# An expert loop rotated by half a block: the down projection of block j-1 between the row transposes and the SwiGLU transposes of block j

## The diff under test

The loops of TensorE, ScalarE, GpSimd and SyncE are cut into pieces and put together again with the down projection of block j-1 (and what follows it: the copy out of PSUM, the scatter and the reload of the down weights) moved behind the row transposes of block j. The first and last blocks are peeled off these loops. VectorE keeps its order, except that the copy of the scatter's indices, with its wait for the earlier scatter, moves from the head of the block to behind the split of the rows. The trip count that the loops read is one lower.

```diff
 # TensorE
-            with pe.Fori(0, turns) as i:
-                for b in range(2):
-                    pe.wait_ge(xt_copied, 4 * i + 2 * b + 2)
-                    pe.wait_ge(gu_split, 2 * GU_PARTS * i + GU_PARTS * b + GU_PARTS)
...
-                    frames_of_block(b, 2 * i + b + 3, 2 * i + b + 2)
-                    rows_transposed(1 - b, 16 * i + 16 + 16 * b, 4 * i + 2 * b + 1)
-                    pe.wait_ge(h_ready, 2 * i + b + 1)
...
+            def gate_up(b, i):
+                pe.wait_ge(xt_copied, 4 * i + 2 * b + 2)
+                pe.wait_ge(gu_split, 2 * GU_PARTS * i + GU_PARTS * b + GU_PARTS)
...
+            gate_up(0, 0)
+            next_block(0, 0)
+            hidden_transposed(0, 0)
+            with pe.Fori(0, last_turn) as i:
+                gate_up(1, i)
+                next_block(1, i)
+                down(0, i)
+                hidden_transposed(1, i)
+                gate_up(0, i + 1)
+                next_block(0, i + 1)
+                down(1, i)
+                hidden_transposed(0, i + 1)
+            gate_up(1, last_turn)
+            next_block(1, last_turn)
+            down(0, last_turn)
+            hidden_transposed(1, last_turn)
+            down(1, last_turn)
 # ScalarE
+            activated(0, 0)
+            with act.Fori(0, last_turn) as i:
+                activated(1, i)
+                output_rows(0, i)
+                activated(0, i + 1)
+                output_rows(1, i)
 # GpSimd
+            gather_next(0, 0)
+            with pool.Fori(0, last_turn) as i:
+                scatter_rows(0, i)
+                gather_next(1, i)
+                scatter_rows(1, i)
+                gather_next(0, i + 1)
 # SyncE
+            reload_gate_up(0, 0)
+            with sp.Fori(0, last_turn) as i:
+                reload_gate_up(1, i)
+                reload_down(0, i)
+                reload_gate_up(0, i + 1)
+                reload_down(1, i)
 # VectorE
                 for b in range(2):
                     dve.wait_ge(idx_ready, 2 * i + b + 1)
-                    dve.wait_ge(scattered, 32 * i + 16 * b + 16)
-                    nc.vector.tensor_copy(idx_now[:, b:b + 1], idx_new[:, b:b + 1])
...
                     split_rows(1 - b, 4 * i + 2 * b + 2)
+                    dve.wait_ge(scattered, 32 * i + 16 * b + 16)
+                    nc.vector.tensor_copy(idx_now[:, b:b + 1], idx_new[:, b:b + 1])
                     dve.wait_ge(idx_full, 2 * i + b + 3)
                     frames(b, i)
                     split_weights(1 - b, 2 * GU_PARTS * i + GU_PARTS * (b + 1), range(V_SPLIT, GU_PARTS))
```

More of the change, by code:

```diff
@@ L472, in build @@
         GU_PARTS = 4
-        A_SPLIT, V_SPLIT = 4, 3
+        V_SPLIT = 3
         MAX_TURNS = (MAX_BLOCKS + 1) // 2
+        MIN_TURNS = S * TOP_K // EXP_BLOCK // 2
         block = ctx.enter_context(nc.Block())
@@ L606, in _ @@
                 load_expert_down(e, b)
-            turns = sp.value_load(table[0:1, TURNS:TURNS + 1], min_val=1, max_val=MAX_TURNS)
-            with sp.Fori(0, turns) as i:
-                for b in range(2):
[L610 to L624, removed]
@@ L625, in _, with reload_gate_up @@
-            for b in range(2):
-                sp.wait_ge(gu_loaded[b], 32 * turns + 32)
-                sp.wait_ge(wd_loaded[b], 16 * turns + 16)
+            last_turn = sp.value_load(table[0:1, TURNS:TURNS + 1], min_val=MIN_TURNS - 1, max_val=MAX_TURNS - 1)
+            def reload_gate_up(b, i):
+                e = sp.value_load(table[0:1, bass.ds(i + 1 + STREAM1 * b, 1)], min_val=0, max_val=N_EXP - 1)
+                fresh = sp.value_load(table[0:1, bass.ds(i + FRESH + STREAM1 * b, 1)], min_val=0, max_val=1)
+                sp.wait_ge(gu_split, 2 * GU_PARTS * i + GU_PARTS * (b + 1))
+                sp.sem_inc(sp_pace, 1)
+                with sp.If(fresh == 1):
+                    load_expert(e, b)
+                with sp.If(fresh == 0):
+                    sp.sem_inc(gu_loaded[b], 32)
@@ new lines, in reload_down @@
+            def reload_down(b, i):
+                e = sp.value_load(table[0:1, bass.ds(i + 1 + STREAM1 * b, 1)], min_val=0, max_val=N_EXP - 1)
+                fresh = sp.value_load(table[0:1, bass.ds(i + FRESH + STREAM1 * b, 1)], min_val=0, max_val=1)
+                sp.wait_ge(y_full, 2 * i + b + 1)
+                sp.sem_inc(sp_pace, 1)
+                with sp.If(fresh == 1):
+                    load_expert_down(e, b)
+                with sp.If(fresh == 0):
+                    sp.sem_inc(wd_loaded[b], 16)
@@ new lines, in _ @@
+            reload_gate_up(0, 0)
[4 more added lines that the diff above has]
+                reload_down(1, i)
+            reload_gate_up(1, last_turn)
+            reload_down(0, last_turn)
+            sp.wait_ge(gu_loaded[0], 32 * last_turn + 64)
+            sp.sem_inc(sp_pace, 1)
+            sp.wait_ge(gu_loaded[1], 32 * last_turn + 64)
+            sp.sem_inc(sp_pace, 1)
@@ L629, in _ @@
+            sp.wait_ge(wd_loaded[0], 16 * last_turn + 32)
+            sp.sem_inc(sp_pace, 1)
+            sp.wait_ge(wd_loaded[1], 16 * last_turn + 16)
+            sp.sem_inc(sp_pace, 1)
             load_gb("ln3_g", "ln3_b")
-            sp.wait_ge(scattered, 32 * turns + 32)
-            sp.wait_ge(gu_split, 2 * GU_PARTS * turns + GU_PARTS)
+            sp.wait_ge(scattered, 32 * last_turn + 64)
+            sp.sem_inc(sp_pace, 1)
+            sp.wait_ge(gu_split, 2 * GU_PARTS * last_turn + 3 * GU_PARTS)
@@ L744, in _ @@
             pool.wait_ge(acc_stored, 16 * NT)
[L745 to L758, removed]
@@ L759, in _, with gather_next, scatter_rows @@
-            pool.wait_ge(scattered, 32 * turns + 32)
+            last_turn = pool.value_load(table[0:1, TURNS:TURNS + 1], min_val=MIN_TURNS - 1, max_val=MAX_TURNS - 1)
+            def gather_next(b, i):
+                pool.wait_ge(idx_ready, 2 * i + b + 3)
+                pool.sem_inc(pool_pace, 1)
+                pool.wait_ge(xt_full, 4 * i + 2 * b + 2)
+                pool.sem_inc(pool_pace, 1)
+                gather(b, None)
+            def scatter_rows(b, i):
+                pool.wait_ge(scattered, 32 * i + 16 * b + 32)
+                pool.sem_inc(pool_pace, 1)
+                pool.wait_ge(y_ready, 2 * i + b + 2)
+                pool.sem_inc(pool_pace, 1)
+                pool.indirect_dma_start(acc[:, :], bass.IndirectOffsetOnAxis(ap=idx_now[:, b:b + 1], axis=0),
+                                        y_exp[:, b, :], None, compute_op=ALU.add).then_inc(scattered, 16)
@@ L760, in _ @@
+            gather_next(0, 0)
[4 more added lines that the diff above has]
+                gather_next(0, i + 1)
+            scatter_rows(0, last_turn)
+            gather_next(1, last_turn)
+            scatter_rows(1, last_turn)
+            pool.wait_ge(scattered, 32 * last_turn + 64)
             pool.sem_inc(pool_pace, 1)
             for b in range(2):
-                pool.wait_ge(gathered[b], 16 * turns + 16)
+                pool.wait_ge(gathered[b], 16 * last_turn + 32)
@@ L1136, in _ @@
             rows_transposed(0, 16, None)
-            turns = pe.value_load(table[0:1, TURNS:TURNS + 1], min_val=1, max_val=MAX_TURNS)
-            with pe.Fori(0, turns) as i:
-                for b in range(2):
-                    pe.wait_ge(xt_copied, 4 * i + 2 * b + 2)
-                    pe.wait_ge(gu_split, 2 * GU_PARTS * i + GU_PARTS * b + GU_PARTS)
[L1143 to L1148, removed]
-                    frames_of_block(b, 2 * i + b + 3, 2 * i + b + 2)
-                    rows_transposed(1 - b, 16 * i + 16 + 16 * b, 4 * i + 2 * b + 1)
-                    pe.wait_ge(h_ready, 2 * i + b + 1)
-                    for k in range(2):
[L1153 to L1164, removed]
@@ new lines, in gate_up @@
+            def gate_up(b, i):
+                pe.wait_ge(xt_copied, 4 * i + 2 * b + 2)
+                pe.wait_ge(gu_split, 2 * GU_PARTS * i + GU_PARTS * b + GU_PARTS)
+                for k in range(KD):
+                    for n, (x, w) in enumerate(((xgT_hi, gu_hi), (xgT_hi, gu_lo), (xgT_lo, gu_hi))):
+                        mm = nc.tensor.matmul(wide[0][:, HALF * b:HALF * b + HALF], x[:, b, k, :],
+                                              w[b][:, k, :], start=(k == 0 and n == 0),
+                                              stop=(k == KD - 1 and n == 2))
+                mm.then_inc(gu_full, 1)
@@ new lines, in hidden_transposed, with down @@
+            def hidden_transposed(b, i):
+                pe.wait_ge(h_ready, 2 * i + b + 1)
+                for k in range(2):
+                    mm = nc.tensor.transpose(obank[:, 256 * b + P * k:256 * b + P * k + P],
+                                             h_exp[:, b, P * k:P * k + P], ident[:, :])
+                mm.then_inc(ht_full, 1)
+            def down(b, i):
+                pe.wait_ge(ht_copied, 2 * i + b + 1)
+                pe.wait_ge(wd_loaded[b], 16 * i + 16)
+                pe.wait_ge(y_ready, 2 * i + b + 1)
+                for c in range(2):
```

(37 more changed lines are left out.)

## The program it belongs to

```python
def expert_block(args):
    rows, g, e = args
    xb = x_pad[rows]
    hb = jax.nn.silu(xb @ wg[e]) * (xb @ wu[e])
    return (hb @ wd[e]) * g[:, None]
...
routed = jnp.zeros((t + 1, d), h.dtype).at[buf_tok].add(yb.reshape(npad, d))[:t]
```

## Baseline

| what | before |
|---|---|
| time, median of 3 runs | 2250.78 us (2245.94 to 2252.3) |
| span of the profiled execution | 2270.3 us |
| PE, DVE, ACT busy over the span | 87%, 54%, 35% |
| chain that ended last, by engine | PE 59%, DMA 17%, DVE 10%, ACT 5% |
| stretch 1350 to 1500 us: PE busy, granted clock, DMA share | 131.90 us, 0.97, 0.99 |
| stretch 1800 to 1950 us: PE busy, granted clock, DMA share | 129.77 us, 0.91, 0.93 |
| gather of rows, scatter of results: median us to landing | 4.9, 9.1 |

### Its profile

One profiled execution on the slowest core, in us unless ns is written; L12 is line 12 of the kernel. 1 busy time (PEld: TensorE's weight loads), 2 busy tenths in 40 slices (PEclk: granted clock), 3 DMA queues, 4 the chain that ended last, 5 costly groups with the idle time before them and its releaser, 6 DMA issues.

```text
span 2270.3 us, 25962 instructions
## 1 busy us (share of the span) xinstructions
PE 1978.2 (87%) x8153; PEld 1255.5 (55%) x8153; DVE 1222.7 (54%) x2424; ACT 795.1 (35%) x1301; POOL 376.9 (17%) x253
## 2 busy tenths in 40 slices
PE   6999999979989999989897888888888898888880
PEld 3465565744644588657543555655565555556550
DVE  5866334253532421142256676767766766677766
ACT  3114323242431021350211444544444444444442
POOL 7200001000003300000050122222121111212123
PEclk9999999999999999999997999999998988999995
DMA  5110000000240041210116999989999898989864
GB/s 197 65 37 19 11 27 1 1 1 1 94 149 37 37 134 34 98 75 1 56 74 224 289 316 327 281 265 323 320 286 306 262 309 251 322 249 293 274 187 166
DMA packets 225530, 363.01 MB, mean 160 GB/s; under 512 B 13644, under 2 KB 176576, under 8 KB 225472
## 3 DMA queue, kind: packets, MB, share of 16 engines
q1 hardware_dynamic: 202432, 278.33, 35.9%
q0 software_dynamic: 21888, 79.70, 13.8%
q10 hardware_dynamic: 1152, 4.19, 0.5%
HBM read 301.38 MB, written 60.82 MB: 160 GB/s over the span
## 4 chain that ended last, share of the span: by engine, by line
PE 59%; DMA 17%; DVE 10%; ACT 5%; issue 4%; SPq 3%; DVEq 0%; POOLq 0%; POOL 0%; ACTq 0%
DMA gu_w<-in_exp_wu 15%; PE psum L806 12%; PE psum L1161 9%; PE psum L960 5%; DVE gu_lo L1857 4%; PE psum L1007 4%; PE psum L862 4%; PE psum L1145 4%; PE psum L835 3%; PE psum L1058 3%; PE psum L894 3%; PE psum L996 3%; PE psum L779 2%; PE psum L1037 1%; DMA acc<-arena,idx_now 1%
## 5 line engine op out<-in xcount | busy, mean ns | idle before, releaser
L1857 DVE TENSOR_TENSOR gu_lo<-gu_w,gu_hi 128x1024 fp32r<-128x1024 f32 x300 | 353.8, 1221 | 113.3 <-ACT gu_hi L1435 112.8
L1161 PE MATMUL psum<-arena 128*128 128x512 f32 x592 | 322.9, 696 | 38.2 <-DVE arena L1889 38.2
L1435 ACT CAST gu_hi<-gu_w 128x1024 fp32r<-128x1024 f32 x300 | 292.1, 1047 | 148.6 <-DMA gu_w<-in_exp_wu 148.5
L806 PE MATMUL psum<-arena 128*128 128x512 f32 (+1 forms) x640 | 283.6, 604 | 9.3 <-issue 3.2
L1145 PE MATMUL psum<-gu_hi,xgT_hi 128*128 128x512 f32 x592 | 262.2, 443 | 4.7 <-DVE xgT_lo L1848 4.7
L1145 PE MATMUL psum<-gu_hi,xgT_lo 128*128 128x512 f32 x592 | 232.3, 392 | 0.0
L1145 PE MATMUL psum<-gu_lo,xgT_hi 128*128 128x512 f32 x592 | 231.9, 392 | 0.0
L1161 PEld LDWEIGHTS psum<-arena 128*128 128x128 f32 x592 | 124.7, 222 | 193.6 <-issue 136.0
L806 PEld LDWEIGHTS psum<-arena 128*128 128x128 f32 (+1 forms) x640 | 121.0, 191 | 164.0 <-issue 159.6
L1457 ACT COPY arena<-psum 128x1024 f32<-128x1024 f32 x74 | 75.1, 1015 | 375.8 <-PE psum L1161 367.9
L1538 DVE TENSOR_REDUCE negm<-psum 128x1 f32<-128x256 f32 (+7 forms) x128 | 84.2, 673 | 188.6 <-PE psum L866 188.4
(11 more groups left out here) (264 smaller groups left out, 2776.4 us busy)
## 6 DMA issues: line engine op xcount, KB each, us to landing
gu_w<-in_exp_wg SPq DMA_DIRECT2D x65, 1024.0 KB, 9.6
gu_w<-in_exp_wu SPq DMA_DIRECT2D x65, 1024.0 KB, 12.1
arena<-in_exp_wd SPq DMA_DIRECT2D x65, 1024.0 KB, 6.5
h_res<-arena SPq DMA_DIRECT2D x16, 512.0 KB, 2.6
arena<-h_res SPq DMA_DIRECT2D x16, 512.0 KB, 7.4
arena<-in_xkv SPq DMA_DIRECT2D x8, 1024.0 KB, 7.7
arena<-in_w_in SPq DMA_DIRECT2D x12, 512.0 KB, 6.1
arena<-in_x SPq DMA_DIRECT2D x8, 512.0 KB, 5.7
```

What stands on the lines that cost most here:

```text
L806: mm = nc.tensor.matmul(dst[0:m, HALF * half:HALF * half + HALF], w[:, k, c0:c0 + m], hT[:, k, HALF * half:HALF * half + HALF], start=(k = ...
L1161: mm = nc.tensor.matmul(wide[1][:, HALF * c:HALF * c + HALF], hT_exp[:, b, k, :], wd_w[b][:, k, HALF * c:HALF * c + HALF], start=(k == 0), ...
L1435: nc.scalar.copy(gu_hi[b][:, 2 * q:2 * q + 2, :], gu_w[b][:, 2 * q:2 * q + 2, :]).then_inc(gu_rounded, 1)
L1857: nc.vector.tensor_tensor(gu_lo[b][:, 2 * q:2 * q + 2, :], gu_w[b][:, 2 * q:2 * q + 2, :], gu_hi[b][:, 2 * q:2 * q + 2, :].bitcast(F32), A ...
```

## Forecast, written ahead of the run

Bound by turns by the gate and up load wait and nearly full TensorE; changed, 7.5 + 3.1 to 3.7 + 3.6 us plus about one for clock gives 15.5 us a block, some 185 us more: 2435 us, from 2345 to 2520.

## Measured

The edit cost 16.1% of the run time.

The changed kernel took 2614.15 us, median of 4 runs (2603.29 to 2629.4), beside 2249.22 us for the kernel before: a ratio of 1.1607, with a 95% interval of 1.1554 to 1.166. That is 365 us more, and above the range that was forecast. The profiled execution has a span of 2600.7 us.

What follows compares the result with a forecast made beforehand.

Steps and rivals of the forecast that it cites:

- VectorE's tail comes into the open: VectorE's work from the hidden-row copy to the next gate and up, 3.6 us a block, would leave TensorE empty.
- A clock loss of about one us a block: TensorE's idle gap should cost clock; about one us a block was added to 14.2 to 14.8 us.
- a forecast of 15.5 us a block: Gate and up to copy 7.5 us, down projection 3.1 to 3.7, VectorE's tail 3.6, plus about one for clock.
- The forecast's last step: From time a block to the whole loop: 2.5 us more in each of 74 blocks, some 185 us.
- The gather, now right behind a scatter of the same queue, may add a little: On GpSimd's queue, the gather following a scatter might add a little time; no size in us was given.
- The earlier reload takes most of the load wait away: Gate and up load sent before the down projection; most of its wait, 85.1 us of ScalarE idle time, should go.
- The case that the prediction named for a faster kernel: Load wait the true limit, full clock kept, VectorE's tail 1 us: 12.2 us a block, about 2185 us; faster: chance 0.05.

## Review

### Why the prediction was wrong: it priced one of two rings

The main cause of the 365 us is that the rotated orders close two rings, chains of waits that lead back to their own start one block later, and that the longer one sets 17.5 us a block against 13.0 before. The first runs through GpSimd: gather, row transposes, down projection, copy out of PSUM, scatter, next gather. The second is VectorE's tail: SwiGLU transposes, copy, row split, weight split, next gate and up. With the gather put back ahead of the scatter the changed kernel fell from 2614 to 2477 us; with the SwiGLU transposes put back ahead of the older down projection as well it fell on to 2264 us. So 137 us are the first ring on top of the second, 213 us the second by itself, and 12 us are left over the 2252 us of the kernel before.

| time, us, and us a block | SwiGLU transposes behind the older down projection | ahead of it |
|---|---|---|
| scatter, then gather | 2614 (the change), 17.5 | 2745, 19.4 |
| gather, then scatter | 2477, 15.8 | 2264, 12.9 |

The kernel before has 13.0 us a block. The costs do not add up: the table's two upper cells follow the GpSimd ring, which sets the pace whether the tail is hidden or not. Taken out first, it is worth 137 us; taken out with the tail already hidden, 481 us.

Point by point:

- **VectorE's tail comes into the open: right.** The prediction read 3.6 us from the copy of the hidden rows to the next gate and up, and said that the down projection no longer covers it. The changed kernel shows TensorE idle for 3.4 us there in every block.
- **A clock loss of about one us a block: right in kind, somewhat small in size.** The gate and up takes 7.2 us instead of 5.9 us after that idle time; with the gather's order put back it took 7.1, 7.4 and 8.6 us in three blocks in a row. Together tail and clock gave a forecast of 15.5 us a block; with the gather's order put back the loop ran at 15.8 us, and a block of the changed kernel without a gather wait took 15.5 us. The forecast's last step has a small slip: from 13.1 to 15.5 us are 2.4 us a block, 178 us in 74 blocks, where it wrote 2.5 and 185.
- **"The gather, now right behind a scatter of the same queue, may add a little": this step failed.** It saw the queue, not the ring. Putting that order alone back was worth 137 us, and putting that order alone into the kernel before cost 624 us. The lap measured in the changed kernel is 8.6 us for the landing of the gather, 1.1 for the row transposes, 3.45 for the down projection and about 3.8 for the copy out and the issues, 17 us, longer than the 15.5 us of the other ring. The larger of the two sets the pace. The ring could be read from the program, but its largest term was mis-sized too: with the 4.9 us in which the gather landed in the kernel before, the same lap is some 13.3 us, an estimate from these terms, and would have stayed below 15.5. Behind a scatter the gather landed in 8.8 us. I followed the gather only for what it delays, and did not ask what delays it: the scatter ahead of it in the program waits for a down projection that waits for the gather before.
- **The earlier reload takes most of the load wait away: not borne out.** ScalarE's wait for the gate and up load did vanish in the changed kernel, but there 17.5 us a block leave the transfers time. In the kernel without either ring it is back, 85.6 us in 600 us against 65.3 us before, although it reloads in the changed order. Why is open: there the DMA engines are 95% busy at 294 GB/s, and at the same time a third ring, through the landing of the scatter and VectorE's copy of the next indices, took 13.0 and 12.7 us in two laps of the chain that ended last. The case that the prediction named for a faster kernel, 12.2 us a block and about 2185 us, was reached by none of these kernels; the best of them has 12.9 us a block and 2264 us.

The tail and the clock priced at 185 us were measured at 213. The miss is mainly the ring through GpSimd, 137 us, left at "a little".

### What to carry to other kernels

When a loop is rotated, write down for each in-order engine what stands ahead of each statement, and walk from each statement back to itself one turn later. Any closed walk bounds the turn from below by the sum of its latencies, landings of transfers among them, however idle its engines are; take the largest. A statement that prefetches (here the gather) belongs ahead of one that drains (here the scatter), and hiding a second wait is worth nothing, or less, while a longer ring stands.

### What the runs showed of the hardware

- A gather that GpSimd issued some 2 us behind a scatter landed later than one issued ahead of it: in 8.8, 8.7 and 9.1 us in the three kernels with the scatter first, in 4.9, 5.8 and 6.3 us in the three with the gather first. The Trainium skill, DMA: Bandwidth & Descriptors, section "SWDGE vs HWDGE vs iDMA", states that only one queue is allocated for the DMAs that GpSimd's software generates, and under "Two DMAs through the same engine are not ordered" that descriptors of one queue of one DMA engine start in order; the gather's times agree. The scatter's times do not follow the order alone: behind the gather it landed in 9.1, 9.5 and 9.7 us, ahead of it in 6.2 us in the changed kernel but in 9.0 and 9.1 us in the other two.
- The profile's row for a gather says little of its length: in the changed kernel 0.97 us on GpSimd against 8.8 us to landing. The Trainium skill, Perfetto Trace Analysis, section "DMA Instruction — SWDGE (GPSIMD)", states that the end shown is that of descriptor generation and not of the data movement; the two numbers agree.
- The lower clock fell on the stages behind idle time. After 3.4 us of idle time the gate and up of the changed kernel took 7.2 us, against 5.9 us before, its matmuls 0.63 us each at first and 0.39 us later. With the SwiGLU transposes alone put back ahead of the down projection, some 7 us of idle time stood ahead of the row transposes; in one lap these took 1.97 us instead of 1.09 and the down projection 5.13 us instead of 3.45, at a granted clock of 0.63 and inside the ring that caused the idle time. Two prices for such laps, made at the higher clock, were too low: the measured times, for this kernel and for the kernel before with the scatter first, lay 145 and 266 us above their upper ends. With the gather ahead of the scatter the granted clock was 0.81 over 8 us of a gate and up that followed 3.4 us of idle time (1711 to 1719 us) and 1.00 over the 8 us after it.
